# Attention rows cut 256, 512, 512 keys, with output tiles turned in the first bank

## The diff under test

The pieces of a row become 256, 512 and 512 keys, held in columns 256 to 1535 of the three banks. The maximum is taken over the first 768 keys and then the last 512. The output tile is transposed into columns 0 to 255 of the first bank ahead of the step's own transposes, and ScalarE copies it out ahead of the last piece, after VectorE's subtraction of the first piece. The scores of step n+2 wait for that copy. The output projection takes its banks in another order.

```diff
@@ -1094,13 +1094,17 @@
 
             def pieces(n):
 
-                return [(0, 4), (4, 8)] if is_joint(n) else [(0, 4), (4, 8), (8, 10)]
+                return [(0, 4), (4, 8)] if is_joint(n) else [(0, 2), (2, 6), (6, 10)]
 
             cut = [sum(len(pieces(x)) for x in range(n)) for n in range(N + 1)]
             pair_of, half_of = [whole[n] // 2 for n in STEPS], [whole[n] % 2 for n in STEPS]
             ends = [n for n in STEPS if is_joint(n) or half_of[n] == 1]
             turn_of = {n: G for G, n in enumerate(ends)}
             turn_of_pair = {pair_of[n]: turn_of[n] for n in ends if not is_joint(n)}
+
+            def keys(n, k0, k1):
+
+                return S[n % 2][:, 256 + k0 * P:256 + k1 * P]
 
             def flush_of(n):
 
@@ -1195,6 +1199,9 @@
                     pe.wait_ge(head_in[1], loaded_by(h0 + 1))
                     for i in range(2):
                         pe.wait_ge(lo_done, cut[n - 2] + i + 1)
+                        if i == 0 and flush_of(n - 2):
+                            g, f = flush_of(n - 2)
+                            pe.wait_ge(flushed, g * NP + f + 1)
                         for b in range(XB):
                             c0 = (i * XB + b) * CTX
                             for x, (q, k) in enumerate(terms(h0 + i)):
@@ -1221,16 +1228,19 @@
                     for p, (k0, k1) in enumerate(pieces(n)):
                         if n >= 2:
                             pe.wait_ge(lo_done, min(cut[n - 2] + p + 1, cut[n - 1]))
-                        if n == 1 and k0 == 8:
+                            if p == 0 and flush_of(n - 2):
+                                g, f = flush_of(n - 2)
+                                pe.wait_ge(flushed, g * NP + f + 1)
+                        if n == 1 and p == 2:
 
                             pe.wait_ge(ret.logged, ret.turns)
                         if n == 0 and p == len(pieces(n)) - 1:
                             pe.wait_ge(ret.out_done, ret.turns - 2)
                         c0, w = k0 * P, (k1 - k0) * P
                         for x, (q, k) in enumerate(terms(h)):
-                            mm = nc.tensor.matmul(S[n % 2][:, c0:c0 + w], q[:, b * P:(b + 1) * P], k[:, c0:c0 + w],
+                            mm = nc.tensor.matmul(keys(n, k0, k1), q[:, b * P:(b + 1) * P], k[:, c0:c0 + w],
                                                   start=(x == 0), stop=(x == len(terms(h)) - 1))
-                        if p == 0:
+                        if p == 1:
                             mm.then_inc(s_first, 1)
                     mm.then_inc(s_done, 1)
 
@@ -1249,10 +1259,10 @@
                         return
                     pe.wait_ge(exp_done, n + 1)
                     for k0, k1 in pieces(n):
-                        if k0 == 8 and flush_of(n):
+                        if k0 == 0 and flush_of(n):
                             flush(n)
                         for b in range(k0, k1):
-                            tr = nc.tensor.transpose(S[n % 2][:, b * P:(b + 1) * P], probs[n % 2][:, b * P:(b + 1) * P], ident[:, :])
+                            tr = nc.tensor.transpose(keys(n, b, b + 1), probs[n % 2][:, b * P:(b + 1) * P], ident[:, :])
                         tr.then_inc(t_done, 1)
 
                 def flush(n):
@@ -1263,7 +1273,7 @@
                         pe.wait_ge(flushed, max(g * NP + f - 1, 1))
                     for j in range(2):
                         b = heads[2 * f + j]
-                        tr = nc.tensor.transpose(S[n % 2][:, TOK + j * P:TOK + (j + 1) * P], o_tok[:, b, :], ident[:, :])
+                        tr = nc.tensor.transpose(S[n % 2][:, j * P:(j + 1) * P], o_tok[:, b, :], ident[:, :])
                     tr.then_inc(flush_t, 1)
 
                 def joint_values(n):
@@ -1347,7 +1357,7 @@
                     dst = unit.raw[:, heads[2 * f] * P:(heads[2 * f] + 2) * P]
                 elif u >= 2:
                     act.wait_ge(stored[u % 2], 16 * (u // 2))
-                nc.scalar.activation(dst, S[n % 2][:, TOK:TOK + 256], ACT.Copy).then_inc(flushed, 1)
+                nc.scalar.activation(dst, S[n % 2][:, :256], ACT.Copy).then_inc(flushed, 1)
 
             def evacuate(act, n):
                 G = turn_of[n]
@@ -1376,7 +1386,7 @@
                         return
                     act.wait_ge(max_done, n + 1)
                     c = column[n]
-                    nc.scalar.activation(probs[n % 2][:, :TOK], S[n % 2][:, :TOK], ACT.Exp, bias=negmax[:, c:c + 1],
+                    nc.scalar.activation(probs[n % 2][:, :TOK], keys(n, 0, BLK), ACT.Exp, bias=negmax[:, c:c + 1],
                                          accum_out=rsum[:, c:c + 1]).then_inc(exp_done, 1)
 
                 def joint_high(n):
@@ -1397,9 +1407,12 @@
                     if n == 2:
                         act.wait_ge(ret.out_done, ret.turns)
                     for p, (k0, k1) in enumerate(pieces(n)):
+                        if p == 2 and flush_of(n):
+                            act.wait_ge(lo_done, cut[n] + 1)
+                            flush(act, n)
                         act.wait_ge(t_done, cut[n] + p + 1)
                         nc.scalar.activation(pth[F % 2][:, k0:k1, j * P:(j + 1) * P],
-                                             S[n % 2][:, k0 * P:k1 * P].rearrange("p (b q) -> p b q", q=P), ACT.Copy).then_inc(hi_done, 1)
+                                             keys(n, k0, k1).rearrange("p (b q) -> p b q", q=P), ACT.Copy).then_inc(hi_done, 1)
 
                 act.wait_ge(ret.qd_done, ret.qd_count)
                 exp(0)
@@ -1409,8 +1422,6 @@
                     if n == 0:
                         ret.log(act, ret.turns - 1)
                         ret.root(act, ret.turns - 1)
-                    if flush_of(n):
-                        flush(act, n)
                     if n + 1 < N:
                         exp(n + 1)
                     if n - 2 in turn_of:
@@ -1431,7 +1442,7 @@
                         nc.vector.tensor_reduce(negmax[:, c:c + 2], S[n % 2][:, :512].rearrange("p (b k) -> p b k", b=2), AX.X, ALU.max,
                                                 negate=True).then_inc(part_done, 1)
                         return
-                    nc.vector.tensor_reduce(part_max[:, whole[n], 0:1], S[n % 2][:, :512], AX.X, ALU.max).then_inc(part_done, 1)
+                    nc.vector.tensor_reduce(part_max[:, whole[n], 0:1], keys(n, 0, 6), AX.X, ALU.max).then_inc(part_done, 1)
 
                 def maximum(n):
                     dve.wait_ge(s_done, n + 1)
@@ -1440,7 +1451,7 @@
                         nc.vector.tensor_reduce(negmax[:, c + 2:c + 4], S[n % 2][:, 512:1024].rearrange("p (b k) -> p b k", b=2), AX.X, ALU.max,
                                                 negate=True).then_inc(max_done, 1)
                         return
-                    nc.vector.tensor_reduce(part_max[:, whole[n], 1:2], S[n % 2][:, 512:TOK], AX.X, ALU.max).then_inc(rest_done, 1)
+                    nc.vector.tensor_reduce(part_max[:, whole[n], 1:2], keys(n, 6, BLK), AX.X, ALU.max).then_inc(rest_done, 1)
                     dve.wait_ge(part_done, n + 1)
                     dve.wait_ge(rest_done, whole[n] + 1)
                     nc.vector.tensor_reduce(negmax[:, c:c + 1], part_max[:, whole[n], :], AX.X, ALU.max, negate=True).then_inc(max_done, 1)
@@ -1472,11 +1483,8 @@
                             dve.wait_ge(ret.out_stored[k], 16 * (ret.turns // 2))
                     for p, (k0, k1) in enumerate(pieces(n)):
                         dve.wait_ge(hi_done, cut[n] + p + 1)
-                        if k0 == 8 and flush_of(n):
-                            g, f = flush_of(n)
-                            dve.wait_ge(flushed, g * NP + f + 1)
                         nc.vector.tensor_tensor(ptl[F % 2][:, k0:k1, j * P:(j + 1) * P],
-                                                S[n % 2][:, k0 * P:k1 * P].rearrange("p (b q) -> p b q", q=P),
+                                                keys(n, k0, k1).rearrange("p (b q) -> p b q", q=P),
                                                 pth[F % 2][:, k0:k1, j * P:(j + 1) * P].bitcast(f32), ALU.subtract).then_inc(lo_done, 1)
                     inverse(n)
 
@@ -1834,7 +1842,7 @@
             ring = seg.ring
             banks = psum_banks(s, "out_acc", 6)
 
-            order = (1, 4, 0, 3, 2, 5) if last else (0, 1, 3, 4, 2, 5)
+            order = (1, 4, 2, 5, 0, 3) if last else (2, 1, 5, 4, 0, 3)
             place = {order[g % 6]: g + 1 for g in range(KB * nch)}
             banks = [banks[i] for i in order]
             totals = psum_banks(s, "total", 2)
```

## The program it belongs to

```python
def attend(q, k, v):                      # 1024 query tokens, 256 + 1024 keys
    ...
    def block(qi):                        # Q_BLOCK = 128 queries
        s = jnp.einsum('bkgqd,bksd->bkgqs', qi, k).astype(F32) * scale
        p = jax.nn.softmax(s, axis=-1).astype(v.dtype)
        return jnp.einsum('bkgqs,bkse->bkgqe', p, v)
...
o_mla = attend(mq_x, jnp.concatenate([mk_c, mk_x], axis=2), jnp.concatenate([mv_c, mv_x], axis=2))
o_gqa = attend(gq_x, jnp.concatenate([gk_c, gk_x], axis=2), jnp.concatenate([gv_c, gv_x], axis=2))
mix_x = jnp.concatenate([o_ret, merge_heads(o_mla), merge_heads(o_gqa)], axis=-1) @ w_out[i]
```

## Baseline

| what | value |
| --- | --- |
| median of three executions | 3343.19 us |
| profiled execution, its own time | 3342.3 us |
| span in its profile | 3340.4 us |
| TensorE matmul busy | 3284.1 us (98%) |
| TensorE weight load busy | 2785.6 us (83%) |
| VectorE busy | 2244.8 us (67%) |
| ScalarE busy | 1246.4 us (37%) |
| mean granted TensorE clock | 0.997 |

### Its profile

How to read it: one execution, slowest core, us unless ns; L and a number is a source line. 1 busy time by engine, 2 the same in 40 slices (tenths; PEclk the granted TensorE clock), 3 DMA queues, 4 the chain that set the end, 5 groups by cost and what they waited for, 6 DMA issues and landing times. The chain is left out here.

```text
span 3340.4 us, 49280 instructions
## 1 busy us (share of the span) xinstructions
PE 3284.1 (98%) x18340; PEld 2785.6 (83%) x18340; DVE 2244.8 (67%) x3372; ACT 1246.4 (37%) x2073; POOL 1050.9 (31%) x1085
## 2 busy tenths in 40 slices
PE   8999999999999999999999999999999999999998
PEld 4888789998888888888887788789998788888886
DVE  6575678985378888888757453588982665656666
ACT  4332366774332222222224432466772322222222
POOL 0222210112344444444434122300104334343443
PEclk9999999999999999999999999999999999999999
DMA  6455472222112222222111334371212111111111
GB/s 253 152 190 197 149 213 52 70 63 78 33 64 78 79 77 79 76 79 77 38 38 77 125 138 148 111 212 34 75 42 81 38 50 50 44 50 44 57 44 57
DMA packets 99441, 301.83 MB, mean 90 GB/s; under 512 B 12384, under 2 KB 39136, under 8 KB 96992
## 3 DMA queue, kind: packets, MB, share of 16 engines
q1 hardware_dynamic: 99296, 299.86, 26.9%
HBM read 236.63 MB, written 63.18 MB: 90 GB/s over the span
## 5 line engine op out<-in xcount | busy, mean ns | idle before, releaser
L131 POOL TENSOR_TENSOR wlo<-raw,whi 128x256 fp32r<-128x256 f32 x516 | 496.4, 995 | 810.5 <-ACT whi L119 810.5
L2360 DVE SCALAR_TENSOR_TENSOR xT<-down_acc,mod,xT 128x512 f32<-128x512 f32 (+1 forms) x800 | 496.3, 693 | 235.8 <-PE down_acc L194 233.8
L2083 POOL TENSOR_TENSOR hid_lo<-y,hid_hi 128x256 fp32r<-128x256 f32 (+1 forms) x189 | 185.5, 1014 | 622.3 <-ACT hid_hi L2257 622.3
L2246 ACT ACTIVATE up<-up_acc 128x512 f32<-128x512 f32 (+1 forms) x210 | 115.5, 552 | 580.0 <-PE up_acc L194 579.0
L192 PE MATMUL up_acc<-mix_hi,whi 128*128 128x512 f32 (+1 forms) x875 | 323.4, 370 | 1.8 <-DVE mix_lo L487 0.9
L193 PE MATMUL up_acc<-mix_lo,whi 128*128 128x512 f32 (+1 forms) x875 | 322.4, 368 | 0.0
L194 PE MATMUL up_acc<-mix_hi,wlo 128*128 128x512 f32 (+1 forms) x875 | 321.8, 368 | 0.0
L192 PE MATMUL up_acc<-late_hi,whi 128*128 128x512 f32 (+1 forms) x860 | 316.5, 368 | 0.0
L193 PE MATMUL up_acc<-late_lo,whi 128*128 128x512 f32 (+1 forms) x860 | 316.3, 368 | 0.0
L194 PE MATMUL up_acc<-late_hi,wlo 128*128 128x512 f32 (+1 forms) x860 | 316.3, 368 | 0.0
L192 PE MATMUL down_acc<-hid_hi,first_whi 128*128 128x512 f32 (+1 forms) x825 | 304.5, 369 | 1.4 <-DVE xT L2407 1.4
(11 more groups left out here) (367 smaller groups left out, 7436.4 us busy)
## 6 DMA issues: line engine op xcount, KB each, us to landing
raw<-in_w_rest SPq DMA_DIRECT2D x112, 512.0 KB, 3.3
norm_buf<-in_w_ada SPq DMA_DIRECT2D x78, 512.0 KB, 4.3
first_raw<-in_w_rest SPq DMA_DIRECT2D x57, 512.0 KB, 3.3
proj_scratch<-stage SPq DMA_DIRECT2D x18, 640.0 KB, 5.2
raw<-in_w_first SPq DMA_DIRECT2D x21, 512.0 KB, 6.7
ada_raw<-in_w_ada SPq DMA_DIRECT2D x6, 1536.0 KB, 14.2
xT<-proj_scratch SPq DMA_DIRECT2D x4, 1920.0 KB, 9.4
xT<-in_xT SPq DMA_DIRECT2D x8, 640.0 KB, 24.9
```

The source lines that it names most:

```text
L131: m = nc.gpsimd.tensor_tensor(self.lo[k][:, x:x + 256], self.raw[k][:, x:x + 256], self.hi[k][:, x:x + 256].bitcast(f32), ALU.subtract)
L2083: m = nc.gpsimd.tensor_tensor(hid_lo[:, x:z], y[1][:, x:z], hid_hi[:, x:z].bitcast(f32), ALU.subtract)
L2246: nc.scalar.activation(up[half][:, pc:pc + w], ub[c][:, :w], ACT.Copy).then_inc(up_evac, 1)
L2360: nc.vector.scalar_tensor_tensor(xs, db[g % DB][:, :w], mod_of(layer, 5, m, c), xs, ALU.mult, ALU.add).then_inc(added, 1)
```

## On the chip

New time over old: 1.0066, so slower.

The changed kernel takes 3365.07 us (median of four, 3363.47 to 3367.24) against 3343.14 us (four, 3342.70 to 3344.98): a ratio of 1.0066, interval 1.0054 to 1.0078, or 21.9 us slower. The profiled execution took 3367.24 us, with a span of 3365.3 us.

What follows compares the result with a forecast made beforehand. It took TensorE and the two engines feeding it as close to saturated in the attention steps. 27 output-tile steps at 0.27 us cost 7 us, steps without a tile came out even: 3350 us, between 3341 and 3361.

Steps and rivals of the forecast that it cites:

- What bounds the stage: Attention steps, two-term heads: TensorE and its two feeding engines close to saturated, 0.16 us to spare before the exponentials are needed.
- Steps without an output tile: Attention steps turning no tile: ScalarE's earlier copies against a first maximum waiting for 768 keys instead of 512, called even.
- the foretold chain: Output-tile steps: subtraction, tile copy, last piece, exponentials at most 0.55 us late; 0.27 taken, 27 steps, 7 us.
- three-term heads have room: Attention steps of heads with three score terms: enough room, so no loss was counted there.
- the order of the banks in the output projection: Output projection: the changed order of banks moves less than 1 us.
- The other side: Two-term steps: earlier copies shrink VectorE's waits, 0.1 us in about 100 steps, 3333 us; faster by over 0.2% had chance 0.15.

## Afterwards

### Why the prediction was wrong

It forecast 3350 us, between 3341 and 3361, and "slower" as the likeliest outcome. The measured time is 3365.07 us, 21.9 us slower where 7 were forecast. The main cause is that VectorE's first maximum starts later in every step, a delay that the forecast counted as nothing: in the second layer it makes 5.8 of the 10.6 us lost there. That the kernel came out slower, as held likeliest, rests only for about 5 of the 21.9 us on the cause that was named.

**What bounds the stage: right in part.** It said that in heads with two score terms TensorE, VectorE and ScalarE are all nearly full, with 0.16 us to spare before the exponentials are needed. From 2320 to 2480 us of the kernel before, TensorE reads 160.00 us busy, VectorE 146.19 us, but ScalarE only 121.88 us. The 0.16 us were read in a step that turns an output tile. In the two steps without a tile at 2381 and 2385 us the exponentials end 0.62 and 0.35 us before the next transposes, counted the same way; there the scores wait for VectorE's subtractions instead. That TensorE and VectorE are nearly full is why a few tenths of a microsecond per step came through to the end.

**Steps without an output tile: the step that failed.** The prediction put two things side by side, ScalarE starting a few transposes earlier and the first maximum waiting for 768 keys instead of 512, and called them even. They are not. The first maximum starts two 256-key matmuls later, 0.24 us, and VectorE's idle time before it went from 20.6 to 38.9 us in the first layer. Before the second maximum it fell by 8.5 us meanwhile, so 9.8 us were added in all. From 2320 to 2480 us in the second layer the idle time before the first maximum went from 7.7 to 14.2 us. Subtractions come later, and the scores two steps on wait for them. Two such steps took 7.46 us and now take 7.80. With nothing but the first maximum delayed by 0.46 us, the kernel before took 3370.85 us instead of 3342.19 and the two steps 0.47 us more. The delay stands in both steps and is paid once: the step that also folds outputs stays at 3.9 us, the other grows from 3.57 to 4.04 us. With the maxima split 512 and 768 again (pieces 512, 256, 512) the two steps took 7.56 us and the kernel 3352.98 us. So the later first maximum is the main cause: 0.24 of the 0.34 us. An early start alone is no cure: with the first maximum over 256 keys and the second over 1024 the two steps took 7.73 us and the kernel 3371.78 us; VectorE's wait had moved ahead of the 1024-key maximum, 0.43 and 0.25 us. The remaining 0.10 us come with the piece order that has 512 keys last; with the pieces 512, 512, 256 in the new columns the two steps are back at 7.46 us. The head start of ScalarE's copies was 0.08 us (they begin 0.65 us after the weight loads of the transposes, 0.73 before) and bought nothing, since the subtractions behind them begin when VectorE is done with the maxima.

**Steps with an output tile: the foretold chain is there, somewhat smaller in total.** The chain was: VectorE's first subtraction, the tile's copy, the last piece, the exponentials, 0.55 us late at most, half of it taken, 7 us in all. The exponentials begin 0.53 us later than before, counted from the transposes' weight loads (2.77 us against 2.24). The trace shows it, with ScalarE idle 0.45 us before the copy and TensorE 0.28 us before the next transposes. With the copy alone put back behind the last piece the kernel took 3359.76 us, 5.3 us less, and two such steps 8.03 us instead of 8.52, which is 0.25 us a step where 0.27 were taken. The wait for VectorE exists because tile and first piece share a bank. The Trainium skill, PSUM — Partial Sum Buffer, section "PSUM bank collisions raise a hardware error", says that two engines may not access one bank in the same partitions at the same time, reads included; no run here tries it.

**The sum.** In the second layer, 24 pairs x 0.24 us for the first maximum, 18 x 0.10 for the order and 6 x 0.49 for the copy make 5.8 + 1.8 + 2.9 = 10.5 us, against 10.6 measured there. The three sizes are themselves differences of measured pairs, so this shows that nothing large is missing, not that each size is exact. The first two terms were missing from the forecast; the third was in it with 12 x 0.27 = 3.2 us. That three-term heads have room was right for this change: their pairs without a tile stay at 8.49 us, while a first maximum 0.69 us later in the kernel before took them to 8.83. For the order of the banks in the output projection it allowed less than 1 us. From the first layer's attention to the second's the profile grew by 1.1 us, behind the second's by nothing (842.56 and 842.58 us); no run moved that order alone.

**The other side.** The way to 3333 us was VectorE's waits shrinking because copies start earlier. They grew.

### What to carry to other kernels

- Where a reduction over a row is split to overlap with the matmuls that make it, two numbers decide: when the first part may start, and how much is left to read after the last matmul. Here a pair of steps took 7.46 us with 512 + 768 keys, 7.80 with 768 + 512 and 7.73 with 256 + 1024, though the order of the pieces differed too. Before reordering pieces, redo both.
- On an engine that is over 90% busy in a stage, as VectorE was here (146.19 of 160 us), do not set a longer idle time off against a head start on another engine without following both. Follow the ring, here scores, maximum, subtraction, scores, and ask which link sets the next start.
- A small copy moved ahead in an in-order queue brings its own wait with it; 0.45 us of waiting stood in front of a copy of 0.39 us.

### What the runs showed of the hardware

The granted clock of TensorE was low for a part of 10 us at the start of the first layer's attention in the changed kernel's profile and not in that of before. The stretches 455 to 460 and 460 to 465 us, first before, then after (columns: stretch, its us, busy us of PE, PEld, DVE, ACT, POOL with instructions, granted clock, DMA share, GB/s):

```profile
455.00:460.00 5.00, 3.92 (x27) 3.43 (x27) 4.48 (x10) 2.90 (x8) 0.00 (x0) 1.00 0.74 226
460.00:465.00 5.00, 5.00 (x40) 4.74 (x39) 4.33 (x10) 3.68 (x8) 0.00 (x0) 1.00 1.07 328
```

```profile
455.00:460.00 5.00, 4.40 (x19) 3.30 (x18) 3.64 (x8) 2.78 (x5) 0.00 (x0) 0.70 0.87 271
460.00:465.00 5.00, 5.00 (x27) 4.91 (x26) 2.72 (x6) 2.89 (x5) 0.00 (x0) 0.62 1.07 314
```

Means of 0.70 and 0.62 are parts of the stretch at full and parts at half clock (2.4 and 1.2 GHz). Just before, from 450 to 455 us, TensorE was busy 4.07 us in the changed kernel and 4.19 us before: nearly alike. The first three steps took 17.24 us with the lower clock; with only the copy put back and the clock full, 14.21 us. It comes and goes: with the first maximum over 256 keys the first layer's opening took 14.85 us at full clock and the second's 17.90 us, with a mean granted clock of 0.56 from 2205 to 2210 us. With the first maximum late in the kernel before, the first layer's opening took 17.72 us, at 0.60 from 455 to 460 us. Executions of one kernel differ as well: the changed kernel took 3363.47 us at a mean granted clock of 0.997 and 3367.24 us at 0.995. About 3 us of a single profile's difference can come from here, so the causes above rest on medians and on steps that repeat.
